# Turning gathered rows on VectorE instead of TensorE in an expert stage

**Trace summary.** The page is one execution under the profiler, slowest core; times in us unless marked ns, Lnnn a source line. Parts: engine busy times, 40 slices in busy tenths (PEclk is TensorE's granted clock), DMA queues, the critical chain, the costliest instruction groups (busy, mean ns, idle before and its releaser), DMA issues.

```text
span 1550.9 us, 17168 instructions
## 1 busy us (share of the span) xinstructions
PE 1480.5 (95%) x6625; PEld 772.1 (50%) x6625; DVE 536.0 (35%) x1157; ACT 460.8 (30%) x954; POOL 325.6 (21%) x351
## 2 busy tenths in 40 slices
PE   4998899999999999999999999999999899999997
PEld 2676454444676454444676444454454533333332
DVE  1074410666543230476543211222143622212215
ACT  2223541221855252221854031233232111111112
POOL 1020100444000120356000000004422243342400
PEclk9999999999999999999999999999999899999999
DMA  9656024231030211211010313110711599999996
GB/s 351 236 209 224 11 101 148 93 109 55 1 112 1 98 55 55 82 55 55 1 56 1 109 55 109 55 38 20 257 45 75 191 373 401 414 409 394 405 397 229
DMA packets 85688, 235.86 MB, mean 152 GB/s; under 512 B 16880, under 2 KB 24822, under 8 KB 71400
## 3 DMA queue, kind: packets, MB, share of 16 engines
q1 hardware_dynamic: 70562, 206.10, 35.3%
q0 software_dynamic: 13824, 24.98, 4.4%
q10 hardware_dynamic: 1222, 3.70, 0.6%
HBM read 268.48 MB, written 16.80 MB: 184 GB/s over the span
## 4 chain that ended last, share of the span: by engine, by line
PE 88%; DVE 3%; ACT 3%; issue 3%; DMA 2%; POOL 1%; SPq 0%; POOLq 0%; DVEq 0%; ACTq 0%
PE PS L1884 18%; PE PS L2358 11%; PE PS L2050 9%; PE PS L2116 7%; PE PS L2384 6%; PE PS L1964 5%; PE PS L1861 4%; PE PS L2215 4%; PE PS L2114 4%; PE PS L1986 3%; PE PS L1974 3%; PE PS L2159 2%; DMA RING<-in_w_mod_dram 1%; PE PS L2186 1%; PE PS L2347 1%
## 5 line engine op out<-in xcount | busy, mean ns | idle before, releaser
L1884 PE MATMUL PS<-RH,RING 128*128 128x512 f32 (+1 forms) x864 | 318.9, 527 | 3.4 <-DMA RING<-in_w_in_dram 3.4
L1884 PEld LDWEIGHTS PS<-RH,RING 128*128 128x128 f32 x864 | 164.7, 193 | 148.8 <-issue 136.0
L2050 PE MATMUL PS<-RING,RY 128*128 128x512 f32 x320 | 139.5, 593 | 0.0
L2358 PE MATMUL PS<-RING,RM 128*64 128x512 f32 x384 | 112.7, 593 | 2.9 <-DVE RM L1707 2.9
L1341 DVE SCALAR_TENSOR_TENSOR RM<-RM,COL 128x512 f32<-128x512 f32 (+1 forms) x180 | 114.1, 701 | 0.1
L2116 PE MATMUL PS<-RH,RING 128*128 128x512 f32 x256 | 114.1, 594 | 0.0
L1383 DVE TENSOR_REDUCE SMALL<-PS 128x1 f32<-128x768 f32 (+1 forms) x80 | 67.9, 849 | 128.8 <-PE PS L1964 128.8
L655 POOL TENSOR_SCALAR SMALL<-SMALL 128x1 f32<-128x1 f32 (+1 forms) x32 | 9.9, 309 | 466.0 <-ACT WS L886 227.3
L1964 PE MATMUL PS<-RK,RH 96*128 96x256 f32 (+1 forms) x288 | 105.0, 484 | 1.4 <-ACT WS L1033 1.1
L2050 PEld LDWEIGHTS PS<-RING,RY 128*128 128x128 f32 x320 | 60.1, 190 | 71.2 <-issue 71.2
L657 POOL TENSOR_TENSOR SMALL<-SMALL 128x1 f32<-128x1 f32 (+2 forms) x54 | 56.5, 1046 | 87.3 <-DVE SMALL L1315 84.7
(11 more groups left out here) (370 smaller groups left out, 2175.4 us busy)
## 6 DMA issues: line engine op xcount, KB each, us to landing
RING<-in_w_in_dram SPq DMA_DIRECT2D x18, 2048.0 KB, 8.0
RING<-in_w_mod_dram SPq DMA_DIRECT2D x12, 2048.0 KB, 8.7
X<-in_w_expert_down_dram SPq DMA_DIRECT2D x20, 1024.0 KB, 18.7
RING<-in_w_expert_gate_dram SPq DMA_DIRECT2D x19, 1024.0 KB, 11.2
RING<-in_w_expert_up_dram SPq DMA_DIRECT2D x19, 1024.0 KB, 13.6
RING<-in_w_out_dram SPq DMA_DIRECT2D x8, 2048.0 KB, 8.2
RK<-in_w_expert_gate_dram SPq DMA_DIRECT2D x7, 1024.0 KB, 14.2
RK<-in_w_expert_up_dram SPq DMA_DIRECT2D x7, 1024.0 KB, 16.8
```

The lines of the kernel that those rows point to most:

```text
L1884: last = mm(o[:, 0:T], w[:, k, m * P:(m + 1) * P], HT[:, k, 0:T], start=(k == 0), stop=(k == 7))
L2050: last = mm(PS[:, j % 2, :], YT[:, k, t * P:(t + 1) * P], w[:, k, :], start=(k == 0), stop=(k == 7))
L2358: last = mm(PS[64 * z:64 * z + 64, n % 2, :], XGT[n % 2][:, k, 64 * z:64 * z + 64], free(GU[n % 3][z], [2048, 2], [1, DE], off=DE * k), st ...
```

**Timings so far.**

- median of 3 runs: 1557.33 us (1555.82 to 1557.7)
- profiled execution: 1552.66 us, span 1550.9 us
- mean granted TensorE clock of that execution: 0.990
- busy, share of the span: TensorE: 1480.5 us, 95%
- VectorE: 536.0 us, 35%
- ScalarE: 460.8 us, 30%
- GpSimd: 325.6 us, 21%

**Reference program.**

```python
h2 = _rmsnorm(x, ffn_norm).reshape(B * T, D)              # 512 x 1024
...
for e in range(N_EXPERTS):                                # 32, d_expert 256
    he = jax.nn.silu(xt @ w_gate[e]) * (xt @ w_up[e])     # 1024 -> 256, twice
    y = y + combine[:, e:e + 1] * (he @ w_down[e])        # 256 -> 1024
x = x + y
return _rmsnorm(x, final_norm)
```

**Modification.** For tiles 0, 1 and 2 all stays as it was. From tile 3 on TensorE no longer turns the row tile. VectorE does it from `XG` to `XGT` within SBUF: sixteen transposes, each of 32 partitions by eight 32x32 blocks (256 values in a partition, read 8 values apart), from the partition group q of the rows into the partition group f of the turned tile. The last of them raises `m_xt`. Then one multiply with `FFW` over the whole 128x1024 tile, in place, raises `m_xc`. In VectorE's loop this stands behind `product(n + 1)` and ahead of `down_rows(n)`, as the tile did before, but for tile n + 3 in place of n + 2.

```diff
+PE_TURNS = 3
...
+            def blocks_turned(n):
+                v.wait_ge(g_x[n % 4], 16 * (n // 4 + 1))
+                v.wait_ge(m_gu, n - 1)
+                for q in range(4):
+                    for f in range(4):
+                        last = v.transpose(XGT[n % 2][32 * f:32 * f + 32, :, 32 * q:32 * q + 32],
+                                           free(XG[n % 4][32 * q:32 * q + 32, :], [1, 8], [8, 32], off=256 * f))
+                last.then_inc(m_xt, 1)
+                v.wait_ge(m_xt, n + 1)
+                v.tensor_tensor(XGT[n % 2], XGT[n % 2], free(FFW, [1, 8], [0, P]), ALU.mult).then_inc(m_xc, 1)
+
...
             for n in range(NP):
                 if n + 1 < NP - 1:
                     product(n + 1)
-                if n + 2 < NP:
+                if n + 2 < PE_TURNS:
                     tile_turned(n + 2)
+                if PE_TURNS <= n + 3 < NP:
+                    blocks_turned(n + 3)
                 if n == NP - 1:
                     product(n)
                     pair_sums(0)
...
                 turn_hidden(n)
-                if n + 2 < NP:
+                if n + 2 < PE_TURNS:
                     turn_tile(n + 2)
                 down(n)
```

**Outcome.** The kernel now needs 1.0% more time.

The changed kernel takes **1573.13 us** (median of 4 runs, 1569.92 to 1574.01), the kernel before in the same session 1556.57 us (1555.69 to 1557.7). The ratio is **1.0104**, 95% interval 1.0086 to 1.0122: slower, by 16.6 us. The profiled execution took 1574.01 us with a span of 1572.2 us.

What follows compares the result with a forecast made beforehand. VectorE was taken to become the bound: one first cycle, then twenty of 12.32 us, delay pair 21's down product from 1507.03 to 1517.71. Added to the median, 1557.3 + 10.7 = 1568.0 us; range 1553.5 to 1583.5.

Steps and rivals of the forecast that it cites:

- VectorE becomes the bound: Expert-pair stage: VectorE's cycle of 12.32 us exceeds TensorE's 11.29, so down products wait for VectorE's copy; 10.7 us lost, chance 0.50.
- rival 1: Expert pairs: transposes under 0.554 us hide VectorE's cycle under TensorE's 11.29 us, full transfers hide the gain; 1556.9 us, chance 0.33.
- A transpose: VectorE, sixteen per pair: 0.450 us base plus 0.168 us for spread reads, 0.618 us each, no overlap or gap.
- The other terms: Rest of VectorE's cycle per pair: product 0.483, wait 0.04, multiply 1.217 and copy of the down product 0.692 us.
- the size of the cycle: VectorE's work per pair: 0.483 + 9.89 + 0.04 + 1.217 + 0.692 = 12.32 us.
- TensorE's period: Expert pairs: losing the 0.88 us turn uncovers a wait for ScalarE's copy, so 11.70 falls by only 0.41 to 11.29 us.
- That end: End of the sum: VectorE's last cycle ends at 1517.71, where pair 21's down product can start, instead of 1507.03.
- rival 2: VectorE's transposes cost 0.717 us each, making the cycle 13.90 us; 44 us slower, 1601 us, chance 0.10.
- rival 3: Expert pairs: transposes hide and DMA finds more throughput when asked earlier, so 8.6 us come through; 1548.7 us, chance 0.07.
- No overlap between transposes: VectorE: sixteen transposes follow one another with no overlap and no gap, 16 x 0.618 = 9.89 us.
- What was priced at nothing: Waits for the tile's buffer and gathered rows (margin some 5 us), the later copy and scatter, and SP's queue cost nothing.
- The later scatter: The down product's copy, and the scatter with it, come some 7 us later; buffer needed 35 us later, cost nothing.

Runs made afterwards that it cites:

- e1: Changed kernel, but each transpose reads 32 neighbouring values at a time instead of values 8 apart (output wrong): 1556.19 us, ratio 0.9997.
- e3: e1 with only half of the down weights loaded for the main pairs from pair 3 on (output wrong): 1549.04 us, ratio 0.9957.
- e4: Kernel before, with only half of the down weights loaded for the main pairs from pair 3 on (output wrong): 1553.15 us, ratio 0.9987.
- e6: Changed kernel, but VectorE copies the down product between the eighth and ninth transpose, not behind all sixteen and the multiply: 1568.41 us, ratio 1.0068.
- e7: Changed kernel, but ScalarE, not VectorE, copies the second half of the down product for pairs 0 to 20: 1555.76 us, ratio 0.9995.
- e2: Changed kernel, but each transpose writes the partition group that it reads, so both groups change once in four (output wrong): 1561.13 us, ratio 1.0022.
- e10: Changed kernel, but each transpose reads group q and writes group q+1, both changing once in four (blocks land elsewhere): 1555.68 us, one run.
- e5: Changed kernel, but the sixteen transposes read at eight steps (1, 2, 3, 4, 5, 8, 16, 32 apart; values wrong): 1557.89 us, one run.
- e8: Changed kernel, transposes reordered: the written group changes once in four, the read group every time: 1573.78 us, ratio 1.0121.
- e9: e8 with ScalarE also copying the second half of the down product for pairs 0 to 20: 1556.64 us, ratio 1.0006.

**Why the prediction came out as it did.**

The stage lengths of the profiles, with the period that repeats in each:

| | VectorE's work per pair from start to start, us | period that repeats, us | stage, us | median, us |
|---|---|---|---|---|
| before | about 2.5 | 11.70 | 268.28 | 1556.57 |
| changed | 12.52 | 12.52 | 286.45 | 1573.13 |
| e1 (contiguous) | 9.3 | 11.37 | 268.32 | 1556.19 |
| e3 (contiguous, fewer bytes) | 9.3 | 11.37 | 261.29 | 1549.04 |
| e4 (before, fewer bytes) | about 2.5 | 11.69 | 265.90 | 1553.15 |
| e6 (copy in the middle) | 12.63 | 12.63 | 282.37 | 1568.41 |
| e7 (copy on ScalarE) | 11.92 | 11.92 | 267.31 | 1555.76 |
| e2 (own group) | 11.06 | 11.37 | 271.33 | 1561.13 |
| e10 (next group) | 11.05 | 11.37 | 271.19 | 1555.68 (one run) |
| e5 (eight steps) | 11.44 | 11.44 | 269.13 | 1557.89 (one run) |
| e8 (other order) | 12.52 | 12.52 | 285.67 | 1573.78 |
| e9 (other order, copy on ScalarE) | 11.92 | 11.92 | 267.25 | 1556.64 |

**VectorE becomes the bound: shown.** The chain, the full stretches and TensorE's wait behind VectorE's copy are as forecast, and e1, which only makes the same sixteen instructions cheaper, takes the loss away. The sum was too small, 10.7 us against 16.6 us between the medians; the stated range was wide enough to take in rival 1 as well. Its terms:

- *A transpose, forecast 0.618 us from start to start: 0.647.* The base was 0.435 us (forecast 0.450), the price of spread values 0.20 us (forecast 0.168), and the gap 0.013 us (forecast none). The row that priced the spread, the reduction of 128 values, came nearest of the three in the earlier trace rows, and was still 16% low. How much of that is luck stays open: its two reductions differ in their results too (32 and 4 in a partition), so their 84 ns were never shown to be the price of the reading alone.
- *The other terms were too large*, because I added durations where the instructions overlap. Product, multiply and copy come to 2.39 us as durations of the earlier trace rows and to 0.39 + 1.14 + 0.60 = 2.13 us from start to start, with 0.04 us of wait inside the transposes' 10.40. **The step that failed is the size of the cycle**: the transposes with their wait came out 0.47 us longer than forecast and the other terms 0.26 us shorter, so that 12.32 lies as near to 12.52 us as it does because two errors offset each other. In the stage that is 20 x 0.20 = 4.0 us, and 0.3 us in the first iteration.
- *The clock was not in the sum.* Three times the granted clock fell to its lower level of 1.2 GHz for 3.41 us; in the profile of before the stage had no such stretch. The stretches (granted clock is the last but two):

```profile
1253.54:1256.95 3.41, 3.41 (x12) 0.97 (x10) 3.31 (x6) 0.00 (x0) 2.80 (x3) 0.50 1.01 390
1277.43:1280.84 3.41, 3.41 (x10) 1.19 (x8) 3.34 (x6) 0.60 (x1) 2.80 (x3) 0.50 0.67 192
1478.82:1482.23 3.41, 3.41 (x12) 0.97 (x8) 3.34 (x6) 0.60 (x1) 1.27 (x2) 0.50 1.03 382
```

The first fall slows the gate and up products of pair 1 (8.81 us, before 7.09): VectorE's first two products are 4.45 us apart instead of 2.76, 1.7 us. That is ahead of the first of the new transposes, and e8, with the same cycle, has 2.75 us there. So this part belongs to the profiled execution and not to the change. The cycles over the other two falls last 12.99 and 13.07 us instead of 12.52. The cycle ahead of the third fall lasts 12.87 us at the full clock: ScalarE's Silu started 1.6 us behind the gate and up products (1475.34, 1476.95), for a reason that no row names. These three cycles add 1.4 us. With 10.7, 4.0, 0.3 and 1.7 us that is 18.1 of the stage's 18.2 us; without the 1.7 it is 16.4 us, close to the 16.6 between the medians.

Ahead of the falls TensorE had long stops: it was busy for 1.86 us from 1250.13 to 1253.54, for 1.07 us from 1274.02 to 1277.43 and for 1.37 us from 1475.41 to 1478.82. In the stage of all profiles here there are twelve falls, each just behind or in a stop of TensorE of 1.5 to 3.7 us (e2: 3.22, 2.59 and 2.94 us). But stops like these passed without a fall too (2.50 us at 1492.74 in the kernel before, some 1.6 us in each cycle of the changed one). What brings a fall stays open.

**TensorE's period, forecast 11.29 us: 11.37** (e3). The mechanism is as predicted, and the stop for ScalarE's copy was sized right: 0.82 us in place of 0.37 + 0.88 us of turns, where 0.84 was forecast. What the sum missed is that the products behind a stop take longer: the down product 3.65 instead of 3.58 us, as it already did at 1514.89 in the earlier trace rows, and gate and up 6.89 instead of some 6.87.

**Nothing to measure (rival 1): right that the transfers hide a gain, wrong in the point from which it decides.** I set VectorE's cycle against TensorE's 11.29 us and got 0.554 us for a transpose. e7 shows a cycle of 11.92 us costing nothing. With all its bytes the stage took no less than 267 us in any profile, whoever set the period (before, e1, e7, e9), and 261 us with fewer (e3). So the cycle to beat lies near 11.9 us in e7. e7 has the shorter end besides: from product 22 to the last it takes 12.28 us, the changed kernel 15.80. With its own end and start the changed kernel would have come to the 268.28 us of before at a cycle of some 11.8 us, (11.8 - 2.13) / 16 = 0.60 us for a transpose. That is an estimate from these stages; no run has this cycle. The forecast's own 0.618 us lay close to that edge.

**That end was in the sum, but unseen.** The sum ended with the down product of pair 21 behind VectorE's last copy, which is where it went in the trace (1528.31). What I did not see is that another place for the copy makes the end 4.1 us shorter (e6).

**Twice the price for each spread value (rival 2)** falls: the price is 0.20 us, not 0.267, and e5 shows that it does not grow with the distance. **Faster (rival 3)** falls by e1: transposes that hide do not make DMA find more throughput.

**No overlap between transposes: shown**, by e2, e8 and e10. The Trainium skill (VectorE: DVE Perf Modes, Two Vector instructions with no wait between them) names both sides, the group where an input starts and that where the output starts; the prediction had used the output alone. The runs agree with both: 0.647 us where either changes every time (the changed kernel, e8), 0.53 us where neither does.

**What was priced at nothing stayed there**: VectorE has no wait for gathered rows (4.3 us of idle time ahead of all 336 transposes, 0.013 us each). The later scatter did no harm that a row shows.

**What to carry to other kernels.**

When work moves to an idle engine, add up that engine's cycle from start to start, not by durations, and compare it with the slowest of all the others, transfers included: here 12.52 us lost 17 us and 11.92 us lost nothing, though TensorE alone could do 11.37. This loop was mended by taking another 0.6 us off that engine (a copy given to ScalarE), not by reordering its queue, though the order decided once more at the end of the loop. Two details of an access pattern set the price of sixteen small instructions: the step between the values that are read, and whether the group of partitions changes from one to the next.

**What was not expected of the hardware.**

- Reading fp32 values 2 apart is free for VectorE's transpose (0.434 against 0.428 us), 3 apart costs 0.10 us for 256 values and 4 or more apart 0.18 to 0.21 us, with the two largest steps slightly cheaper (0.606 us at 16, 0.621 us at 32).
- A 32x256 transpose within SBUF costs the same whether or not it moves to another group of partitions (8.87 and 8.88 us for sixteen).
- A transpose that overlaps the one before it lasts 0.59 us in the trace instead of 0.63 and comes every 0.53 us: the interval from start to start, not the duration, tells what it costs.
